# A two-layer hybrid diffusion step: residual, cache and outputs held with channels on partitions

### What does this kernel compute?

```python
def mixer(h, p, ctx_kv, rope):
    proj = h @ p['w_in']
    ...
    q = (rms_norm(q_a, p['q_norm_w']) @ p['w_qb']).reshape(B, L, N_HEADS, QK_NOPE + QK_ROPE)
    c_kv = rms_norm(kv_a[..., :KV_LORA], p['kv_norm_w'])
    k_pe = kv_a[..., KV_LORA:]
    ...
    kv_up = (kv_all[..., :KV_LORA] @ p['w_kvb']).reshape(B, Lk, N_HEADS, QK_NOPE + V_HEAD)
    ...
    y_a = block_attention(qf, k, v).reshape(B, L, N_HEADS * V_HEAD) * jax.nn.silu(g_a)
    y_b = b_gate * depthwise_conv(c_gate * x_conv, p['conv3_w'], p['conv3_b']) * jax.nn.silu(g_b)
    y_c = multiscale_pool(x_pool, p['pool_w'], p['pool_scale']) * jax.nn.silu(g_c)
    ...
    y_d = u * jax.nn.silu(g_d)
    branches = jnp.stack([y_a, y_b, y_c, y_d], axis=2)
    outs = jnp.einsum('blic,icd->blid', branches, p['w_bproj'])
    gates = jax.nn.sigmoid(merge_logits.reshape(B, L, N_BRANCH, D_MODEL))
    merged = jnp.sum(gates * outs, axis=2)
    return merged @ p['w_out'], new_kv

# for each of the two streams, in two layers:
        mod = (jax.nn.silu(c) @ w_ada[l] + b_ada[l])[:, None, :]
        shift, scale, gate = jnp.split(mod, 3, axis=-1)
        h = rms_norm(y_s, norm_w[l]) * (1 + scale) + shift
        out, _ = mixer(h, p, cache_kv[:, l], rope)
        y_s = y_s + gate * out
    y_sample = rms_norm(y_s, final_norm_w)
```

### Which lines change?

The host hands over x, the cache and the outputs with channels first, and the residual in DRAM is kept so as well. The output stage makes its weights stationary, so its PSUM has channels on partitions: the gate becomes a per-partition scalar, and gate and residual are one VectorE instruction. Squares of the new residual are summed on ScalarE and VectorE as it is made, one matmul with ones per 512 tokens then gives the sum over channels, and the next pass's input is loaded with channels on partitions, multiplied by the inverse root and modulated, with no transposes. The gate rows of the modulation are turned to columns like shift and scale, and these turns stand behind the matmuls of their step. In the low-rank stage the key projections come ahead of the query norm, squares are added on VectorE ahead of one matmul per 512 tokens, the projections of branch A's gate are spread over the stage, and the cached keys and their output need no transposes. In attention the scores of two items ahead are issued first, then the product with V four items back, then the transposes; five buffers of P replace four, and the copies of the transposes lag by one more. The diff, cut to its core (TensorE, ScalarE, VectorE, SyncE in this order):

```diff
+    xin = [di("x0", [D, TG[0]]), di("x1", [D, TG[1]])]
+    cache = di("cache", [2, 320, 256])
...
+        def norm_pieces(nxt, n):
+
+            if nxt == (0, 1):
+                return (2 * (n - 20), 2 * (n - 20) + 1) if 20 <= n < 28 else ()
+            if nxt == (1, 0):
+                return (2 * n, 2 * n + 1)
+            return (n // 2,) if nxt == (1, 1) and n % 2 == 0 else ()
+
+        def ga_share(gs, m):
+
+            f0, f1, fn = ga_parts(gs)
+            steps = 8 * gs.NH
+            return f1 + (fn - f1) * m // steps, f1 + (fn - f1) * (m + 1) // steps
+
+        def ga_parts(gs):
+
+            return (4, 8, 16) if gs.GEN else (2, 5, 8)
 
...
-            def norm_back(l, g, tt):
-                pe.wait_ge(act_tile, (l, g, "nx", tt))
-                xv = nx_v(tt)
-                for kq in range(4):
-                    key = (l, g, "nt", tt, kq)
-                    b = claim(key, act_tile if kq % 2 else dve_tile, key)
-                    for j in range(4):
-                        k = kq * 4 + j
-                        ins = t.transpose(bk(b, j * 128, j * 128 + 128), xv[:, k * 128:(k + 1) * 128], ident)
...
-            def rms_sum(l, g, name, nch, th):
-                pe.wait_ge(act_tile, (l, g, name + "sq", nch - 1, th))
-                key = (l, g, name + "sum", th)
-                b = claim(key, act_tile, (l, g, name + "rt", th))
-                group(bk(b), [(ones, sq_v(c)) for c in range(nch)], key)
...
+            def ada_turn(la, nb, i):
+                key = ("adat", la, nb)
+                b = claim(key, dve_tile, key)
+                pe.wait_ge(dve_tile, ("ada", la, nb))
+                for j in range(4):
+                    ins = t.matmul(bk(b, j * 2, j * 2 + 2), lhsT=brow_v(i)[:, j * 128:(j + 1) * 128], rhs=ident2, start=True, stop=True)
+                ins.then_inc(*pe_tile.up(key))
+
+            def square_sum(src, made, key, freed):
+                pe.wait_ge(*made)
+                b = claim(key, act_tile, freed)
+                group(bk(b), [(ones, src)], key)
+
+            def group_sums(l, g):
+
+                for th in range(GS[g].NH):
+                    square_sum(os2_v(th), (dve_tile, (l, g, "os2", th)), (l, g, "rsum", th), (l, g, "rsq", th))
...
+                def ga_units(m0, m1):
+                    for m in range(m0, m1):
+                        proj(l, g, "ga", m // gs.NH, m % gs.NH, "act")
+
                 n = 0
                 for c in range(4):
                     for th in range(gs.NH):
                         proj(l, g, "qa", c, th, alt(n))
                         n += 1
-                for th in range(gs.NH):
-                    rms_sum(l, g, "q", 4, th)
+                if (l, g) != ORDER[0]:
+                    group_sums(*ORDER[ORDER.index((l, g)) - 1])
+                n = 0
...
+                        group(bk(b), [(kw[:, k, :], hT_v(g, k, th * 512, th * 512 + 512)) for k in range(16)], key)
+                ga_units(0, f0)
+                for th in range(gs.NH):
+                    square_sum(sq_v(0) if th == 0 else sq_v(1), (dve_tile, (l, g, "qadd", th)), (l, g, "qsum", th), (l, g, "qrt", th))
+                for th in range(gs.NH):
+                    square_sum(ksq_v(th), (dve_tile, (l, g, "kadd", th)), (l, g, "ksum", th), (l, g, "krt", th))
+                ga_units(f0, f1)
                 wq = [wt(("wqb", l, g, q)) for q in range(3)]
...
+                        ga_units(*ga_share(gs, h * gs.NH + th))
...
-                            ins = t.transpose(bk(b, j * 128, j * 128 + 128), cv_v(i)[:, j * 128:j * 128 + 128], ident)
-                        ins.then_inc(*pe_tile.up(key))
-                pe.wait_ge(dve_tile, (l, g, "kn", 1, gs.NH - 1))
-                pe.wait_ge(act_tile, (l, g, "kpf", gs.NH - 1))
-                for tt in range(gs.NT):
-                    key = (l, g, "kvt", tt)
-                    b = claim(key, act_tile if alt(tt) == "act" else dve_tile, key)
-                    t.transpose(bk(b, 0, 128), ckn_v(g, 0, tt * 128, tt * 128 + 128), ident)
-                    t.transpose(bk(b, 128, 256), ckn_v(g, 1, tt * 128, tt * 128 + 128), ident)
...
+                pe.wait_ge(dve_tile, (l, g, "kb", 1, gs.NH - 1))
...
 
...
-                    buf = 0 if gs.GEN else (i // gs.QB) % 2
+                    buf = (i // gs.QB) % 2
                     group(bk(b, 0, nq), [(V_v(kb0 // 128 + kt, h * 128, h * 128 + 128), PT_v(g, buf, kt, kt + 1, 0, nq)[:, 0, :]) for kt in range(nkt)], key)
 
                 n_it = len(it)
                 scores(0)
                 scores(1)
-                for i in range(n_it + 3):
-                    if 0 <= i - 3 < n_it:
-                        values(i - 3)
+                for i in range(n_it + 4):
+                    if i + 2 < n_it:
+                        scores(i + 2)
+                    if 0 <= i - 4 < n_it:
+                        values(i - 4)
                     if 0 <= i - 2 < n_it:
                         turn(i - 2)
-                    if i + 2 < n_it:
-                        scores(i + 2)
...
                     for th in range(gs.NH):
                         proj(l, g, "gd", c, th, "act")
+                    if a:
+                        ada_turn(*a, 8 + c)
...
-                nxt = NEXT[(l, g)]
-                steps = 0 if nxt is None else GS[nxt[1]].NT + 1
-                did = 0
-                ticks = out_ticks(gs)
-                for cb in range(4):
-                    wl = [wt(("wout", l, g, cb, q)) for q in range(4)]
-                    for tt in range(gs.NT):
-                        key = (l, g, "o", cb, tt)
+                for j in range(16):
+                    w = wt(("wout", l, g, j))
+                    wv = wslot(w).rearrange("p (k m) -> p k m", k=16)
+                    for th in range(gs.NH):
+                        n = j * gs.NH + th
+                        key = (l, g, "o", n)
                         b = claim(key, dve_tile, key)
-                        group(bk(b), [(mg_v(g, j, tt * 128, tt * 128 + 128), wslot(wl[j // 4]).rearrange("p (k m) -> p k m", k=4)[:, j % 4, :])
-                                      for j in range(16)], key)
-                        for q in range(4):
-                            w_last[wl[q]] = key
-                        for _ in range(ticks[cb * gs.NT + tt]):
-                            if 1 <= did < steps:
-                                norm_back(*nxt, did - 1)
-                            did += 1
-                while did < steps:
-                    if did >= 1:
-                        norm_back(*nxt, did - 1)
-                    did += 1
+                        group(bk(b), [(wv[:, k, :], mg_v(g, k, th * 512, th * 512 + 512)) for k in range(16)], key)
+                        if nxt == (0, 1) and n == 18:
+                            square_sum(ns2_v(), (dve_tile, (0, 1, "ns2")), (0, 1, "nsum", 0), (0, 1, "nrt", 0))
+                    w_last[w] = key
 
...
+            def norm_apply(l, g, m):
+                k, th = m % 16, m // 16
+                act.wait_ge(dve_tile, (l, g, "nx", m))
+                a.activation(out=hT_v(g, k, th * 512, th * 512 + 512), in_=nx_v(l, g, m), func=AF.Identity,
+                             bias=shift_c(l, g, k), scale=scale_c(l, g, k)).then_inc(*act_tile.up((l, g, "na", m)))
+
+            def root(out, key_sum, key, nfeat):
+                act.wait_ge(pe_tile, key_sum)
+                a.activation(out=out, in_=bk(bank_of[key_sum]), func=AF.Sqrt, bias=epsT[:], scale=1.0 / nfeat).then_inc(*act_tile.up(key))
+
+            def group_roots(l, g):
+                for th in range(GS[g].NH):
+                    root(rs_v(th * 512, th * 512 + 512), (l, g, "rsum", th), (l, g, "rsq", th), D)
...
+                def ga_units(m0, m1):
+                    for m in range(m0, m1):
+                        c, th = m // gs.NH, m % gs.NH
+                        evict(y_v(g, 0, c, th * 512, th * 512 + 512), (l, g, "ga", c, th), AF.Silu)
...
                 own()
-                for i in range(n_it + 2):
+                for c in range(2):
+                    act.wait_ge(d_kvo[c], (l, g))
+                for i in range(n_it + 3):
                     if i < n_it:
                         act.wait_ge(dve_tile, (l, g, "mx", i))
-                        if i >= 4:
-                            act.wait_ge(pe_tile, (l, g, "pt", i - 4, 8 if nkt > 8 else 0))
...
                         key = (l, g, "pt", j, 0)
-                        buf = 0 if gs.GEN else (j // gs.QB) % 2
+                        buf = (j // gs.QB) % 2
                         prev = (j // gs.QB) * gs.QB - 1 - (0 if gs.GEN else gs.QB)
                         if prev >= 0:
...
-                own()
-                NT = GS[nxt[1]].NT
-                norm_front(*nxt, 0)
-                for tt in range(NT):
-                    if tt + 1 < NT:
-                        norm_front(*nxt, tt + 1)
-                    norm_back(*nxt, tt)
-
```

(159 more changed lines are left out.)

808 lines of the change are left out of this document (350 added, 458 removed).

### What does the profiler show before the change?

How to read it: one execution, slowest core, us unless ns; L and a number is a source line. 1 busy time by engine, 2 the same in 40 slices (tenths; PEclk the granted TensorE clock), 3 DMA queues, 4 the chain that set the end, 5 groups by cost and what they waited for, 6 DMA issues and landing times.

```text
span 5948.6 us, 67164 instructions; the slowest of 8 cores (5902.1 to 5948.6 us)
## 1 busy us (share of the span) xinstructions
PE 5327.6 (90%) x24740; PEld 2451.6 (41%) x24740; DVE 2158.8 (36%) x3450; ACT 1592.5 (27%) x2927; POOL 492.9 (8%) x932
## 2 busy tenths in 40 slices
PE   5786898899999997999977868999999998789997
PEld 2333343444444443444443434444444444334443
DVE  0436435334222233442225363554322224354223
ACT  1336433111111123711132464421111112381111
POOL 1000000110000000011100000000000000001110
PEclk7779998999999997999989999999999999799998
DMA  9320354674445485588884202234444348489998
GB/s 183 69 49 1 56 94 71 100 115 80 77 74 83 72 198 88 88 137 157 151 197 86 49 1 40 46 64 70 79 75 84 69 89 204 88 188 147 153 152 191
DMA packets 175295, 597.33 MB, mean 100 GB/s; under 512 B 19760, under 2 KB 26288, under 8 KB 168184
## 3 DMA queue, kind: packets, MB, share of 16 engines
q0 software_dynamic: 133632, 479.26, 48.5%
q1 hardware_dynamic: 41344, 113.78, 6.2%
HBM read 1030.44 MB, written 41.71 MB: 180 GB/s over the span
## 4 chain that ended last, share of the span: by engine, by line
PE 79%; DVE 8%; ACT 4%; DMA 4%; issue 4%; SPq 0%; DVEq 0%; POOL 0%; ACTq 0%; POOLq 0%
PE psum L347 74%; DVE arena L1036 2%; DVE smax L1220 2%; DMA arena<-w_ada 2%; DMA arena<-scr 1%; DVE psum L1289 1%; PE psum L517 1%; ACT arena L877 1%; PE psum L518 1%; PE psum L528 1%; PE psum L369 1%; DVE arena L1247 1%; ACT arena L842 1%; PE psum L387 1%; DMA arena<-x 0%
## 5 line engine op out<-in xcount | busy, mean ns | idle before, releaser
L347 PE MATMUL psum<-arena 128*128 128x512 bf16 x21360 | 4734.4, 385 | 128.5 <-DVE arena L1036 32.8
L347 PEld LDWEIGHTS psum<-arena 128*128 128x128 bf16 x21360 | 2108.5, 99 | 2730.3 <-issue 339.3
L1036 DVE TENSOR_TENSOR arena<-psum,arena 128x512 f32<-128x512 f32 (+3 forms) x700 | 475.0, 679 | 2532.3 <-PE psum L347 2307.1
L716 ACT ACTIVATE arena<-psum 128x512 f32<-128x512 f32 (+2 forms) x794 | 462.8, 591 | 2457.0 <-PE psum L347 2424.1
L1036 DVE TENSOR_TENSOR arena<-arena 128x512 f32<-128x512 f32 (+10 forms) x862 | 592.9, 706 | 124.8 <-ACT arena L918 26.8
L705 POOL DMA_DIRECT2D arena<-w_in x600 | 317.6, 530 | 3005.5 <-PE psum L347 2562.0
L1289 DVE SCALAR_TENSOR_TENSOR psum<-arena,pv,psum 128x512 f32<-128x512 f32 x336 | 253.5, 755 | 236.1 <-PE psum L347 201.0
L517 PE MATMUL psum<-arena 128*128 128x512 bf16 (+1 forms) x448 | 172.0, 384 | 152.6 <-ACT arena L842 150.6
L1220 DVE TENSOR_REDUCE smax<-psum 128x1 f32<-128x1280 f32 (+1 forms) x192 | 216.2, 1128 | 181.5 <-PE psum L518 153.8
L842 ACT ACTIVATE arena<-psum,smax 128x1280 bf16<-128x1280 f32 (+1 forms) x192 | 200.1, 1042 | 148.8 <-DVE smax L1220 125.9
L877 ACT ACTIVATE arena<-identb,pv 128x128 bf16<-128x128 bf16 x768 | 227.3, 388 | 0.0
(11 more groups left out here) (96 smaller groups left out, 1512.5 us busy)
## 6 DMA issues: line engine op xcount, KB each, us to landing
arena<-w_in POOLq DMA_DIRECT2D x600, 512.0 KB, 7.1
arena<-w_bproj POOLq DMA_DIRECT2D x128, 512.0 KB, 6.9
arena<-w_ada POOLq DMA_DIRECT2D x96, 512.0 KB, 8.6
arena<-w_out POOLq DMA_DIRECT2D x64, 512.0 KB, 8.6
scr<-arena SPq DMA_DIRECT2D x96, 256.0 KB, 10.0
arena<-scr SPq DMA_DIRECT2D x24, 1024.0 KB, 15.1
arena<-x SPq DMA_DIRECT2D x12, 1024.0 KB, 12.4
arena<-x SPq DMA_DIRECT2D x48, 256.0 KB, 14.8
```

The source lines that it names most:

```text
L347: ins = t.matmul(out, lhsT=a, rhs=b, start=(i == 0), stop=(i == len(pairs) - 1))
L716: a.activation(out=out, in_=bk(bank_of[key], 0, n, parts), func=func, scale=scale).then_inc(*act_tile.up(done or key))
L1036: d.tensor_tensor(out=out, in0=x, in1=y, op=op).then_inc(*dve_tile.up(key))
```

### How fast was the old version?

| | before |
|---|---|
| time, three runs | 5935.2 us median (5923.74 to 6050.31) |
| profiled execution, its own time | 5949.68 us |
| its span on the slowest core (core 4) | 5948.6 us; the other cores 5902.1 us and up |
| TensorE matmul busy | 5327.6 us (90%) |
| VectorE, ScalarE busy | 2158.8 us (36%), 1592.5 us (27%) |
| mean granted TensorE clock, core 4 | 0.938 of full |
| chain of waits that ended last | TensorE 79%, VectorE 8%, ScalarE 4%, DMA 4%, issue 4% |
| HBM read and written | 1030.44 MB, 41.71 MB |

### What was expected?

TensorE was taken to bound the kernel, busy 5327.6 of 5948.6 us, the change acting through short waits. The terms 105 + 50 + 100 + 60 + 10 - 25 = 300 us gave 5635 us, 8 times in 10 between 5510 and 5790 us.

### Did it help?

New time over old: 0.9596, so faster.

The changed kernel takes 5713.35 us (median of four executions) against 5930.84 us (of four, one more than the table of the kernel before has); the ratio is 0.9596, with a 95% interval of 0.9522 to 0.967. The two fastest executions took 5663.89 and 5664.21 us.

The account below looks back on a forecast made before the run.

Parts of the forecast that it names:

- the transposes of the norm: f32 transposes on TensorE, removed outright: 67.9 us busy plus 86.8 us waiting for ScalarE; 105 of 154.7 us taken as gain.
- the low-rank stages: Channel sums cost 60.3 us busy, 43.0 us waiting; gate projections meanwhile and fewer sums, cache transposes included, gain 100 us.
- The turns of the modulation rows: Turns waited 65.3 us for VectorE; placed behind their step's projections they gain 50 us, waits at the start remaining.
- Attention: Scores waited 152.6 us; the chain from scores over maximum and exponential remains, so less than half, 60 us, is gained.
- The end: The kernel's end, 57.1 us busy in 98, loses a load and a store of the residual, gaining some 10 us.
- The charge of 25 us: Extra VectorE work in the outputs and more table loads were to cost about 25 us.
- The strongest way to the other side: Smaller transfers, issued by SyncE behind output-tile waits, stretch three transitions by 60 us each; attention gains nothing: 5875 us.

### Why the prediction held, and where its terms were off

The forecast was 5635 us, 300 us less than before, within 5510 to 5790 us; measured was 5713.35 us, and a ratio of 0.9596, which is 240 us of 5930.84. Added up by stages, on the median core, the change gave about 270 us. The main cause of the measured outcome is that TensorE stands still for less time in front of norms, modulation rows and attention's small steps, because other matmuls now come first in its program order. Three experiments on the changed kernel show it. With the gate projections of branch A put back to the end of the low-rank stage alone, the four low-rank stages take 604 us instead of 522 (631 in the kernel before). With the turns of the modulation rows put back directly behind their matmuls alone, branches D and B of the first pass take 684 us instead of 565 (623 before, with half as many turns). With the old order of attention put back alone, the four attention stages take 636 us instead of 586 (632 before). These three parts are some 185 of the 270 us; the rest was not undone by itself.

That the sum came so near is in part luck, since its two largest terms missed to opposite sides: the transposes of the norm gave 77 us less than was taken, the low-rank stages 53 us more. Term by term:

- The low-rank stage was taken at 100 us, for fewer sums over channels and for gate projections that run while the norms are made. It gave 153 us. Cut behind the last matmul, the four stages fell by 109 us, but 44 us more of them are now waits for the modulated input, which the kernel before made in the stages ahead. Undoing the place of the gate projections alone takes 82 us back; the remaining 71 belong to the smaller sums, the missing transposes and the order of the key projections, which were not told apart.
- The turns of the modulation rows were taken at 50 us and gave 58, although the change turns 16 rows in these branches where the kernel before turned 8. Turned at once, all 16 wait 82.6 us together and cost 119.
- Attention was taken at 60 us and gave 46, and 50 were lost with the old order put back alone. The term was about right, its reason only partly: it was argued as waiting time of the scores, but with the same matmuls 8.4 us per long attention pass are less idle time and 15.6 us a higher granted clock (0.95 against 0.89).
- The transposes of the norm were taken at 105 of their 154.7 us and gave about 28. This is the mis-sized step: the transposes and their waits are gone, but TensorE waits for the same input in other places. The forecast had warned that the output of layer 0 group 1 is tied to its transfers. It did fall from 110 to 85 us, but the next projection then waits 28.9 us for ScalarE, which modulates the input as it comes in, where the kernel before has no wait, so that nothing was gained there. The output of layer 0 group 0, for which no such allowance was made, gave 3 us, and 2.8 us of waiting follow it. There the matmul that sums the squares of the next input waits 12.5 us for VectorE; moved three tiles back, it took 7 us off this stage and put 4 on the next, and spreading the loads gave nothing. The gain lies in the start, 20 us, and in the output of layer 1 group 0, 12 us. Whether the transfers or the order of the loads hold the other two was not settled.
- The end was taken at 10 us and gave 21.
- The charge of 25 us was near the 32 us that were given back, but by luck, since these came in another place and for another reason. It was meant for more VectorE work in the outputs and more table loads, with no row to take its size from; of the table loads the profiles have 76 instead of 72, 97.5 us instead of 92.4. The 32 us sit in branch D of the last pass, where SyncE issued each load of the final norm behind the landing of the store just issued. With four stores allowed in flight, that stage fell from 187 to 151 us.

The strongest way to the other side, three transitions between passes stretched by 60 us each and no gain in attention (5875 us), did not come about: with the waits behind them, the three transitions changed by 0, +4 and -12 us. Smaller transfers queued behind waits did cost time, but in the final norm.

The Trainium skill's page "Perfetto Trace Analysis", section "Optimization Strategy", says that a kernel in which the most contended engine changes over time may gain by interleaving such stretches. The low-rank stage agrees: gate projections, which keep TensorE busy, between steps that wait for VectorE are worth 82 us.

### What carries over to other kernels?

Where an engine waits for a chain of small steps on other engines, look first for independent work that stands behind the chain in its program order: moving the gate projections forward was worth 82 of the 153 us that the low-rank stages gave. When a load reuses the place of a store, count how many stores may be in flight between them; with one in flight the issuing queue became a chain of round trips, and a stage took 187 us that took 151 with four. And after a change of order, look for the wait that comes next, in the same stage and ahead of the next one, before the whole old wait is booked as gain: here 44 us of waiting only moved across the border between two stages.

### What was not expected of the hardware?

A wait cost more than its own length. With each modulation row turned directly behind its matmuls, sixteen waits of together 82.6 us made two stages 119 us longer, since the granted clock of the stages fell from 0.99 and 0.97 to 0.93 and 0.87 and the same matmuls were busy for 41 us more. In attention two orders of the same matmuls, with nearly the same idle share (84.9 of 263 us and 76.5 of 239 us, 32% in both), were granted 0.89 and 0.95; the one with fewer and longer waits for the exponential (37 of 1.7 us on average against 58 of 0.9 us) got the lower clock. Both means are made of stretches at 1.2 and at 2.4 GHz: in this pass on core 1 the clock record falls to 1.2 GHz 15 times in the old order and 5 times in the new. Which property of the waits sets this was not tested. The Trainium skill's page "TensorE: Matmul & The Clock Gate", section "A second HAM failure mode: psum-queue depth-cycling", tells of a kernel whose matmul groups are parted by short idle times, often enough that its clock goes back and forth. The trace of attention agrees in kind, with these 15 falls.
